# Rotary halves exchanged by transfers inside SBUF, with two pairs of sum banks and separate waits

**Trace summary.** One profiled execution on the slowest core, in us unless ns is written; L12 is line 12 of the kernel. 1 busy time (PEld: TensorE's weight loads), 2 busy tenths in 40 slices (PEclk: granted clock), 3 DMA queues, 4 the chain that ended last, 5 costly groups with the idle time before them and its releaser, 6 DMA issues.

```text
span 1609.8 us, 32074 instructions
## 1 busy us (share of the span) xinstructions
PE 1578.7 (98%) x12422; PEld 1531.6 (95%) x12422; DVE 1126.8 (70%) x1709; ACT 891.0 (55%) x1397; POOL 51.2 (3%) x68
## 2 busy tenths in 40 slices
PE   7989999998999999999999999999999999999998
PEld 6988899998889999999999999999999999999998
DVE  5885677577678656687778665586567887786655
ACT  4655555487676544476556444464445855464443
POOL 0000000000001000003000000000000030000000
PEclk9999999999999999999999999999999999999999
DMA  5433223654434665545554655556655644655553
GB/s 193 141 110 103 66 79 109 193 158 144 166 137 142 211 195 178 184 157 175 152 167 159 210 183 189 187 168 195 195 181 158 190 151 132 208 171 190 184 187 118
DMA packets 73314, 262.09 MB, mean 163 GB/s; under 512 B 8144, under 2 KB 9680, under 8 KB 73232
## 3 DMA queue, kind: packets, MB, share of 16 engines
q1 hardware_dynamic: 69408, 246.89, 48.3%
q0 software_dynamic: 3824, 14.05, 2.5%
HBM read 259.86 MB, written 1.05 MB: 162 GB/s over the span
## 4 chain that ended last, share of the span: by engine, by line
PE 93%; DVE 4%; ACT 1%; DMA 1%; issue 1%; SPq 0%; DVEq 0%; ACTq 0%
PE PS L1553 26%; PE PS L1555 26%; PE PS L1554 26%; PE PS L1804 3%; PE PS L1915 2%; PE PS L1748 1%; PE PS L1816 1%; DVE w_lo L994 1%; PE PS L1738 1%; PE PS L1724 1%; PE PS L1727 1%; PE PS L1725 1%; DVE zf L1328 1%; PE PS L1908 0%; PE PS L1907 0%
## 5 line engine op out<-in xcount | busy, mean ns | idle before, releaser
L1553 PE MATMUL PS<-YH,w_hi 128*128 128x256 f32 (+1 forms) x2748 | 791.5, 288 | 4.3 <-DVE YL L1013 1.7
L1555 PE MATMUL PS<-YH,w_lo 128*128 128x256 f32 (+1 forms) x2748 | 778.6, 283 | 0.0
L1554 PE MATMUL PS<-YL,w_hi 128*128 128x256 f32 (+1 forms) x2748 | 777.8, 283 | 0.0
L994 DVE TENSOR_TENSOR w_lo<-raw,w_hi 128x1024 fp32r<-128x1024 f32 x465 | 570.8, 1232 | 114.6 <-ACT w_hi L538 111.2
L538 ACT ACTIVATE w_hi<-raw 128x1024 fp32r<-128x1024 f32 x465 | 488.4, 1053 | 99.5 <-DMA raw<-stream 49.1
L1553 PEld LDWEIGHTS PS<-YH,w_hi 128*128 128x128 f32 x2748 | 520.1, 189 | 9.2 <-issue 4.1
L1554 PEld LDWEIGHTS PS<-YL,w_hi 128*128 128x128 f32 x2748 | 519.5, 189 | 2.5 <-issue 0.5
L1555 PEld LDWEIGHTS PS<-YH,w_lo 128*128 128x128 f32 x2748 | 521.0, 190 | 0.0
L1554 PE MATMUL PS<-hL,w_hi 128*128 128x256 f32 x832 | 233.4, 281 | 0.0
L1555 PE MATMUL PS<-hH,w_lo 128*128 128x256 f32 x832 | 233.3, 280 | 0.0
L1553 PE MATMUL PS<-hH,w_hi 128*128 128x256 f32 x832 | 233.0, 280 | 0.0
(11 more groups left out here) (299 smaller groups left out, 1421.3 us busy)
## 6 DMA issues: line engine op xcount, KB each, us to landing
raw<-stream SPq DMA_DIRECT2D x465, 512.0 KB, 4.3
work<-stream POOLq DMA_DIRECT2D x24, 512.0 KB, 4.6
X<-x SPq DMA_DIRECT2D x4, 272.0 KB, 3.9
out<-zf SPq DMA_DIRECT2D x8, 128.0 KB, 2.0
work<-rope SPq DMA_DIRECT2D x1, 544.0 KB, 7.1
work<-levels POOLq DMA_DIRECT2D x1, 512.0 KB, 4.1
work<-inv_count POOLq DMA_DIRECT2D x1, 512.0 KB, 4.8
work<-band POOLq DMA_DIRECT2D x1, 408.0 KB, 3.4
```

The lines of the kernel that those rows point to most:

```text
L994: dve.tensor_tensor(w_lo[:, s.slot, :], raw[:, s.slot % RAW, :], f32(w_hi[:, s.slot, :]), ALU.subtract).then_inc(lo_ready, 1)
L1553: pe.matmul(to, wh, xh, start=start, stop=False, skip_group_check=True)
L1554: pe.matmul(to, wh, xl, start=False, stop=False, skip_group_check=True)
L1555: return pe.matmul(to, wl, xh, start=False, stop=stop, skip_group_check=True)
```

**Timings so far.**

- time, median of three: 1610.67 us
- the profiled execution: time, span: 1611.65 us, 1609.8 us
- TensorE busy: 1578.7 us (98%)
- VectorE busy: 1126.8 us (70%)
- ScalarE busy: 891.0 us (55%)
- chain that ended last: TensorE 93%, VectorE 4%, ScalarE 1%, DMA 1%
- mean granted TensorE clock: 0.995

**Task.**

```python
def apply_rope(x, cos, sin):
    x1, x2 = jnp.split(x, 2, axis=-1)
    return jnp.concatenate([x1 * c - x2 * s, x1 * s + x2 * c], axis=-1)

# latent heads (mla): q, k = [nope 128 | rope 64], normed over 192
# window heads (swa): q, k of 128, normed and turned over the whole 128
q = rms_norm(q, g_qn)
q = concatenate([q[..., :128], apply_rope(q[..., 128:], cos, sin)])
...
# second layer: four taps of convolution, two gates per direction, a scan each way
xc = conv_b + sum(up[:, tap:tap + T] * conv_w[tap] for tap in range(4))
h = a_t * h + b_t
```

**Patch.** There are five parts. The start waits for the column constants and the identity separately, and for the identity only after the first norm. The permutation products are gone: ScalarE issues transfers from SBUF to SBUF that write the exchanged halves of XG into ROT, and the sine tables' first halves are negated once. The sums of a unit go to banks 0 and 1 or 2 and 3 in turn, so that a unit's sums wait for the unit two before. The reciprocal of the latent keys' roots is done in two halves around the next unit. In the second layer VectorE's splits and convolutions move ahead of the scans, and ScalarE's split ahead of the roots where a group ends.

```diff
@@ sync
-            sp.dma_start(C[:], cols).then_inc(p_loaded, 16)
+            sp.dma_start(C[:], cols).then_inc(cols_loaded, 16)
...
-            sp.dma_start(ident[:], mats[:, 2, :]).then_inc(p_loaded, 16)
+            sp.dma_start(ident[:], mats[:, 2, :]).then_inc(ident_loaded, 16)
             sp.dma_start(TAB[:], rope).then_inc(c_loaded, 16)
-            for i, m in enumerate((swap64, swap128)):
-                sp.dma_start(m, mats[:, i, :]).then_inc(c_loaded, 16)
@@ scalar, unit_squares
                 last.then_inc(usq_ready, 1)
+                if kind != "mk":
+                    act.wait_ge(usq_ready, i + 1)
+                    half = 32 if kind in ("pe", "mq") else 64
+                    heads_in = slice(0, 1) if half == 32 else slice(0, 2)
+                    for m0 in range(0, P, 2 * half):
+                        m1, m2 = m0 + half, m0 + 2 * half
+                        act.dma_start(ROT[b][m0:m1, heads_in, :], XG[m1:m2, b, heads_in, :]).then_inc(swapped[b], 16)
+                        act.dma_start(ROT[b][m1:m2, heads_in, :], XG[m0:m1, b, heads_in, :]).then_inc(swapped[b], 16)
@@ scalar, odd_layer
                     if g and r == 0:
+                        split(ring("gate", n).at(LEAD))
                         roots(g - 1)
                         for m in inputs[:1]:
                             tap(*m, False)
-                        split(ring("gate", n).at(LEAD))
@@ vector, unit
-                        dve.tensor_tensor(ROT[b], PS[:, 2:4, 0:T1], TAB[:, 3:4, :].to_broadcast([P, 2, T1]), ALU.mult).then_inc(us_read, 1)
...
+                        dve.wait_ge(swapped[b], 16 * swaps_up_to(i))
...
+                            step.up(dve.tensor_tensor(ROT[b], ROT[b], TAB[:, 3:4, :].to_broadcast([P, 2, T1]), ALU.mult))
@@ vector, even_layer
+                    if i and p - 1 in UNIT_AT and UNITS[i - 1][0] == "mk":
+                        invert(i - 1, 0)
+                        unit(i)
+                        invert(i - 1, 1)
+                        finish(i - 1, True)
+                        split(even(p + LEAD))
@@ vector, odd_layer
-                    if not turn and n < STEPS - 1:
+                    if n < STEPS - 1:
                         split(ring("gate", n).at(LEAD))
+                    if not turn:
+                        for m in inputs:
+                            conv(*m)
                     for m in SCANS_AT.get(n, ()):
                         weighed(m // 4, m % 4)
                         scans(m // 4, m % 4)
-                    for m in inputs:
-                        conv(*m, not turn)
                     if turn:
-                        split(ring("gate", n).at(LEAD))
-                        for m in INPUTS_AT.get(n, ()):
-                            split(ring("u", m).at(LEAD))
+                        for m in inputs:
+                            conv(*m)
@@ vector
-            dve.wait_ge(p_loaded, 32)
             norm(0, None, T1, 0, C_N0)
+            dve.wait_ge(ident_loaded, 16)
@@ tensor, unit
-                    if i and UNITS[i - 1][0] == "mk":
-                        pe.wait_ge(ums_ready, roots_before(i))
-                    elif i:
-                        pe.wait_ge(us_read, turns_before(i))
+                    a0 = 2 * b
+                    if i >= 2 and UNITS[i - 2][0] in KEYS:
+                        pe.wait_ge(ums_ready, roots_before(i - 1))
+                    elif i >= 2:
+                        pe.wait_ge(us_read, reads_before(i - 1))
...
-                    if kind in ("pe", "mq"):
-                        last = pe.matmul(PS[:, 2, 0:T1], swap64, XG[:, b, 0, :], start=True, stop=True)
-                    elif kind != "mk":
-                        for a in range(2):
-                            last = pe.matmul(PS[:, 2 + a, 0:T1], swap128, XG[:, b, a, :], start=True, stop=True)
                     last.then_inc(uss_done, 1)
```

More of the change, by code:

```diff
@@ L271, in program @@
         TAB = part(4, T1)
-        swap64, swap128 = part(P), part(P)
         cf = G[:, 0:5, :]
@@ L314, in program @@
         x_loaded = [sem(f"x_loaded{j}") for j in range(4)]
-        p_loaded, c_loaded, x_ready = sem("p_loaded"), sem("c_loaded"), sem("x_ready")
+        cols_loaded, ident_loaded, c_loaded, x_ready = sem("cols_loaded"), sem("ident_loaded"), sem("c_loaded"), sem("x_ready")
         consts, warm_ready, zeroed = sem("consts"), sem("warm_ready"), sem("zeroed")
@@ L331, in program @@
         us_read, qms_ready, qroot_ready = sem("us_read"), sem("qms_ready"), sem("qroot_ready")
+        swapped = [sem(f"swapped{b}") for b in range(2)]
         ga_tanh, gate_ready, mr_ready, sink_done, s_done, nb_ready, e_done, p_ready = sem("ga_tanh"), sem("gate_ready"), sem("mr_ready"), sem("sink_done"), sem("s_done"), sem("nb_ready"), sem("e_done"), sem("p_ready")
@@ L412, in roots_before, with reads_before, swaps_up_to @@
             return sum(kind in KEYS for kind, _ in UNITS[:i])
-        def turns_before(i):
-            return sum(kind != "mk" for kind, _ in UNITS[:i])
+        def reads_before(i):
+            return sum(kind not in KEYS for kind, _ in UNITS[:i])
+        def swaps_up_to(i):
+            return sum({"mk": 0, "pe": 4, "mq": 4, "sk": 2, "sq": 2}[kind] for kind, _ in UNITS[i % 2:i + 1:2])
         block = ctx.enter_context(nc.Block())
@@ L1005, in norm @@
                 if xr is None:
+                    dve.wait_ge(cols_loaded, 16)
                     for k in range(1, FIRST):
@@ L1302, in unit @@
                     dve.wait_ge(uss_done, i + 1)
+                    a0 = 2 * b
                     if kind in KEYS:
                         if kind == "mk":
-                            dve.scalar_tensor_tensor(RT[:], PS[:, 0:2, 0:T1], 1.0 / 192, SQPE[:, None, :].to_broadcast([P, 2, T1]),
+                            dve.scalar_tensor_tensor(RT[:], PS[:, a0:a0 + 2, 0:T1], 1.0 / 192, SQPE[:, None, :].to_broadcast([P, 2, T1]),
                                                      ALU.mult, ALU.add).then_inc(ums_ready, 1)
@@ L1308, in unit @@
                             dve.wait_ge(cf_ready, 5)
-                            dve.tensor_scalar(RT[:], PS[:, 0:2, 0:T1], 1.0 / 128, EPS, ALU.mult, ALU.add).then_inc(ums_ready, 1)
+                            dve.tensor_scalar(RT[:], PS[:, a0:a0 + 2, 0:T1], 1.0 / 128, EPS, ALU.mult, ALU.add).then_inc(ums_ready, 1)
                     elif kind == "pe":
-                        step.step(dve.tensor_scalar(SQPE[:], PS[:, 0, 0:T1], 1.0 / 192, EPS, ALU.mult, ALU.add))
+                        dve.tensor_scalar(SQPE[:], PS[:, a0, 0:T1], 1.0 / 192, EPS, ALU.mult, ALU.add).then_inc(us_read, 1)
@@ L1312, in unit @@
+                        dve.wait_ge(us_read, 1)
                     else:
                         n = 2 * j if kind == "mq" else NH + 2 * j
-                        dve.tensor_copy(qscale[0:96, n:n + 2, 0:2], PS[0:96, 0:2, 0:2])
-                        dve.tensor_copy(qscale[0:80, n:n + 2, 2:3], PS[0:80, 0:2, 2:3])
-                    if kind in ("pe", "mq"):
-                        dve.tensor_tensor(ROT[b][:, 0, :], PS[:, 2, 0:T1], TAB[:, 1, :], ALU.mult).then_inc(us_read, 1)
-                        step.up(dve.tensor_tensor(XG[:, b, 0, :], XG[:, b, 0, :], TAB[:, 0, :], ALU.mult))
-                    elif kind != "mk":
-                        dve.tensor_tensor(ROT[b], PS[:, 2:4, 0:T1], TAB[:, 3:4, :].to_broadcast([P, 2, T1]), ALU.mult).then_inc(us_read, 1)
-                        step.up(dve.tensor_tensor(XG[:, b], XG[:, b], TAB[:, 2:3, :].to_broadcast([P, 2, T1]), ALU.mult))
@@ L1323, in finish @@
-                def finish(i):
+                        dve.tensor_copy(qscale[0:96, n:n + 2, 0:2], PS[0:96, a0:a0 + 2, 0:2])
+                        dve.tensor_copy(qscale[0:80, n:n + 2, 2:3], PS[0:80, a0:a0 + 2, 2:3]).then_inc(us_read, 1)
+                    if kind != "mk":
+                        dve.wait_ge(swapped[b], 16 * swaps_up_to(i))
+                        if kind in ("pe", "mq"):
+                            step.up(dve.tensor_tensor(ROT[b][:, 0, :], ROT[b][:, 0, :], TAB[:, 1, :], ALU.mult))
+                            step.up(dve.tensor_tensor(XG[:, b, 0, :], XG[:, b, 0, :], TAB[:, 0, :], ALU.mult))
+                        else:
+                            step.up(dve.tensor_tensor(ROT[b], ROT[b], TAB[:, 3:4, :].to_broadcast([P, 2, T1]), ALU.mult))
+                            step.up(dve.tensor_tensor(XG[:, b], XG[:, b], TAB[:, 2:3, :].to_broadcast([P, 2, T1]), ALU.mult))
@@ L1324, in finish, with invert @@
+                def invert(i, a):
+                    dve.wait_ge(uroot_ready, roots_before(i) + 1)
+                    step.up(dve.reciprocal(UR[:, a, :], UR[:, a, :]))
+                def finish(i, inverted=False):
                     kind, j = UNITS[i]
                     b, pair = i % 2, slice(2 * j, 2 * j + 2)
-                    if kind in KEYS:
-                        dve.wait_ge(uroot_ready, roots_before(i) + 1)
```

(35 more changed lines are left out.)

**Estimate beforehand.** The prediction took TensorE, busy for 98% of the span, to bound the kernel. It summed start 3.7 + products 7 + waits and clock 5 + second layer 2 - transfers 2 = 15.7 us, so 1595 us, range 1587 to 1604.

**Outcome.** New time over old: 0.9957, so close to no change.

The changed kernel takes 1603.88 us (median of eight runs, 1600.86 to 1606.41) against 1611.12 us of the kernel before beside it (eight runs). The ratio is 0.9957, with a 95% interval of 0.9946 to 0.9968: 0.43% faster, 7.2 us. The prediction was 1595 us.

The account below looks back on a forecast made before the run.

Parts of the forecast that it names:

- the start: At the kernel's start, VectorE makes the first pair without the identity's load, for which TensorE idles 3.97 us: 3.7 us gained.
- the second layer: Convolutions move ahead of scans in the second layer; TensorE waits 3.9 us for them, of which 2 us counted as gained.
- the units' part: First layer's rotation units: 7 us gained for fifteen permutation products, 5 for bank waits and clock, 2 charged for transfers.
- I charge 2 us: Cost set against the gains for thirty small transfers issued by ScalarE and VectorE's wait for them: 2 us.
- Products and banks: In the units, removing thirty product instructions gains 7 us; two pairs of sum banks, with waits and clock, gain 5.
- the 5: Gain in the units from the 3.50 us bank wait, a similar 1.2 us wait and 3.4 us of clock: 5 of 8.
- that fullness: VectorE is nearly full in the units, busy 7.36 of 8 us in the first slow-clock window; hence only 5 us counted.
- The way it named for ending slower: Ten rotated units hold VectorE about 2 us each; late splits stall TensorE: 20 us plus 5 of clock, about 1620 us.

**Why the prediction was wrong.**

It forecast 1595 us and 16 us gained; 7.2 us were gained. It had the start and the second layer too small and the units of the first layer on the wrong side. That the time still fell, to the upper edge of the range of 1587 to 1604 us, is owed to the two parts it had counted too small, and not to the units.

The main cause of the measured outcome: the units' part, counted as 10 us of gain (7 for the products, 5 for the wait and the clock, 2 charged for the transfers), cost 3.3 us, and the whole gain comes from the start and the second layer. With the start's and the second layer's parts alone the kernel took 1600.6 us; with the units' part as well 1603.9.

The runs split the units' part into three terms that lead from one to the other:

| kernel | us | step |
|---|---|---|
| start and second layer only | 1600.6 | |
| and no products, two pairs of banks, no transfers, VectorE's order of before | 1594.5 | -6.1 |
| and the transfers | 1598.3 | +3.8 |
| and the new order of VectorE's work (the change) | 1603.9 | +5.6 |

For the first and for the last step the intervals of its two kernels are clear of each other; those of the middle one overlap (0.9882 to 0.9913 and 0.9907 to 0.9934), so its size is loose, and 1598.3 is not clearly better than 1600.6. By the ratios to the kernel before the steps are -5.6, +3.7 and +6.0 us. Each row is one kernel built so, and the second leaves out the exchange of the halves.

- "I charge 2 us" for the transfers and VectorE's wait for them: this step failed. In the change they cost 8.3 us: without transfers it took 1595.5 us. More than half came from what they met. The change puts the next unit between the two halves of a key's reciprocal, so VectorE stands at the landing (2.40 us once) ahead of the second half, the finish and a slab's split. The late split frees its slab's buffer late, the next load starts late, ScalarE's squares come late, TensorE stands another 2.04 us, and a granted clock of 0.57 follows over 8 us. Without transfers that wait was 0.6 us. With the order of before put back, and the transfers kept, the kernel took 1598.3 us; with the order put back but no transfers it made no difference that could be measured (1594.5 against 1595.5). So the order did no harm that could be measured but for the wait inside it. The prediction did not look at that part of the change.
- Products and banks were counted as 7 + 5 = 12 us; together they brought 6.1, taken without the transfers and in the old order. The term that was wrong is the 5. The wait of 3.50 us for the sum banks did not end with two pairs but moved one unit on: without the transfers and in the old order, TensorE still waited 4.2 us there, for ScalarE's squares, which wait for the buffer that VectorE frees when it finishes the unit two before. VectorE is what is short there: one key's reciprocal takes 3.55 us, and VectorE was busy 7.2 of 8 us around the wait in the kernel before. So the second set of banks moved the wait to the next thing that VectorE frees. The prediction named that fullness and counted 5 of the 8 us in spite of it. Over the units of that run TensorE was idle 82.40 - 75.71 = 6.7 us, and its clock of 0.94 stands for 0.06 * 82.4 = 4.9 more, against 6.4 and 3.5 in the kernel before: the 5 us measured as nothing.
- The start was counted as 3.7 us and gave 5.9. VectorE's first pair came 4.51 us earlier, where the prediction, taking the squares' end at 7.83 for the bound, had about 4. What it left out is the pace of TensorE, whose cause is not shown: its eight sums took 4.00 us after the idle 3.97, and 2.35 without it.
- The second layer was counted as 2 us of the 3.9 and gave 5.0: 2.8 of that wait, 1.6 of a wait for a split, and 1.7 of a clock that stood at 0.83 in 10 us, less 1.2 us of a wait that grew.
- The way it named for ending slower, VectorE's wait for the transfers with late splits and a slow clock behind it, is the mechanism of the wait of 2.04 us; it was given 25 us, and all that the transfers cost was 8.3.

Not settled: how the 6.1 us divide between the products and the banks, as no run has one without the other; that the banks brought nothing is read from the waits and the clock. Nor how the 3.8 us of the transfers in the old order divide between ScalarE's issuing and the landing. In the order of the change, issuing from GpSimd shortened VectorE's wait for the roots by 3.2 us and lengthened its wait for the halves by 4.9.

**What to carry to other kernels.**

Before counting what taking work from the busiest engine brings, look at what that engine waits for in the same stretch: where a wait ends in the work of another engine that is nearly full, as here, a second buffer moves it to the next thing that engine frees, and the trace of before can show that next wait (4.23 us of ScalarE, hidden behind the 3.50 us of TensorE). A wait for a transfer costs less at a place where little else is held up (3.8 us here); put ahead of work that frees a ring of loads, it came back as a late load, a stall and a slow clock (8.3 us), so issue early and wait behind that work. At a start, look for a wait on several loads at once of which only one is needed: it is cheap to take apart, and here the engine behind it also ran faster (2.35 us against 4.00 for the same eight sums).

**What the runs showed of the hardware.**

The transfers inside SBUF are small and not short: 34 KB landed 2.4 us after ScalarE's issue (median), 136 KB 3.2; issued by GpSimd, 2.0 and 3.7. The Trainium skill ("DMA: Bandwidth & Descriptors", "Anatomy of one DMA — SWDGE (gpsimd) path") puts a fixed cost of about 2 us on a transfer that GpSimd issues, most of it in the confirmation that the data has landed; the 2.0 us of GpSimd's 34 KB agrees with that, and ScalarE's 2.4 us is of that size.

Each issue held ScalarE for half a microsecond or more (median 517 ns for the first of a pair, 613 for the second), and a unit with four transfers kept ScalarE from its own work for 2.5 to 2.6 us.

TensorE's granted clock fell in a stretch that was nearly full otherwise, and what it cost did not follow the length of the stall ahead of it. In the changed kernel the windows behind a stall of 4.73 us (0.76 and 0.81) and the one behind a stall of 2.04 us (0.57) both stand for 0.43 * 8 = 3.4 us, and one behind a wait of 0.81 us (0.79) for 1.7. In the kernel before, the window from 96 to 104 us, right behind the stall of 3.50 us, still showed 1.00, and the dip came in the next two (0.78 and 0.80), behind a second wait of 1.17 us. In sum the clock cost somewhat less than the stalls: over the units of the changed kernel TensorE was idle 90.70 - 80.08 = 10.6 us, and the clock of 0.91 stands for another 0.09 * 90.7 = 8.2 us; over those of the kernel before, 87.70 - 81.35 = 6.4 and 0.04 * 87.7 = 3.5.
